# Whole-array attention scores, transposed root rows, grouped FFN squares and an earlier start in a decoder layer on eight cores

## The chip, the cores and the metric

One Trainium2 chip, all eight of its cores, one program on each. A core has TensorE (matrix products, which write to the eight PSUM banks of 128 x 512 float32), VectorE (DVE in the profile), ScalarE (ACT), GpSimd (POOL) and SyncE (SP, which here only issues transfers). The engines run their own instruction queues in order and wait for each other by semaphores. The metric is the time of one execution in device microseconds, that of the slowest core.

## The reference

One layer of a decoder for a prompt of 2048 tokens (and eight short decode sequences of 4 tokens with a paged cache of 2048 keys), D_MODEL 1024:

```python
q, k, v, u, vm = split_projection(rmsnorm(hp, norm_mix_g), w_in)     # 8 heads x 64; u, vm through GELU
z = einsum('bqhd,bkhd->bhqk', q, k) * 64 ** -0.5 + sb_bias           # stick-breaking attention
log_1mb = where(mask, log_sigmoid(-z), 0)
suffix = cumsum(log_1mb, axis=3, reverse=True) - log_1mb
a = where(mask, exp(log_sigmoid(z) + suffix), 0)                     # o_sb = a @ v
o_mlp = u * (tril(w_s) @ vm + b_s)                                   # chunks of 128 tokens, 8 groups
hp = hp + concat(rmsnorm(o_sb), rmsnorm(o_mlp)) @ w_out
gate, up = split(rmsnorm(hp) @ w_up)                                 # D_FF 2816
hp = hp + (gelu(causal_conv3(gate)) * up) @ w_down
hp = hp + sigmoid(rmsnorm(hp) @ w_ple_gate) * (p @ w_ple_proj)
y = rmsnorm(hp, final_norm_g)
```

All is float32. The outputs are y, the new keys and values, the last gate rows of the convolution and the decode rows of vm.

## The kernel before

Each core owns 256 tokens of the prompt and one decode sequence; activations lie with features on partitions and tokens on columns (264 columns: 2 halo, 256 own, 2 state, 4 decode). Each core computes the keys and values of all 2048 tokens itself, in eight tiles of 256, its own tile first.

**Split products.** Weights and activations are split into a high part (ScalarE copies, rounding to FP32R) and a low part (VectorE subtracts), and `split` makes each product of three FP32R matmuls: high-high, high-low, low-high (lines 682 to 684). Where a float32 operand is used directly, a matmul is two passes in the profile. A weight chunk is 128 x 1024; `high(n)` and `low(n)` make its two parts, SP's `load_w(n)` fetches it into the place of its low part. From the output projection on, chunks go round a ring of ten places (`RING`), and SP waits for the use of the chunk ten before.

**Order.** Every engine's work is written out by hand in one order. SP loads own tokens, the gain columns `cols`, then weights. TensorE makes K, V, Q, U, VM of the own tile (lines from 730), then runs 64 attention units (8 tiles of keys x 8 heads). Loop n of attention holds: `scores(n)` for even n, the first half of a projection piece for the next tile (in the last tile `mlp_half`, half as long), `turns(n - 2)` (four transposes of the weighted scores), the second half of the projection piece, small items on banks 2 and 7 (roots, halo and decode attention), and after even n `sums` (weights times values). ScalarE makes two sigmoids a unit, VectorE a scan (`scan`), GpSimd the product (`weigh`).

`scores(n)` makes two units at once, a pair of heads p in banks 0 and 1. The keys of head e lie with their high part in that head's 64 rows and the low part in the other 64; `q_hi` holds the query's high part twice, so a high product over 128 rows covers both. `q_lo` holds it once, so the low products take 64 rows, the two heads in the two halves of the array.

**Root rows.** The reciprocal root of each token's mean square is computed as a column by GpSimd; `root_row(t)` and `om_row` turn such a column into a row on all partitions by a float32 matmul with the identity.

**FFN.** `mean_of_squares(k)` sums the squares of the eight feature blocks by matmuls with a constant, while the first pair of gate and up chunks is multiplied (from k = 3 on, the last four behind it). `root(0)` on ScalarE takes the square root, `inverse(0)` on VectorE the reciprocal, and the order of VectorE there is: low parts of the second pair (UP0 + 2, UP0 + 3), `inverse(0)`, the halo factor, low parts UP0 + 4 to UP0 + 6, then `gate_in(0)`. TensorE waits before each chunk for its low part (`b_lo_done`).

## Time and profile before

| | |
|---|---|
| median of 3 runs | 655.97 us (655.86 to 656.02) |
| profiled execution | 655.43 us |
| span of its slowest core (core 4) | 653.9 us |
| spans of all cores | 649.5 to 653.9 us |
| TensorE busy, matmuls | 635.6 us (97%), 4785 instructions |
| VectorE, ScalarE, GpSimd busy | 435.6, 362.9, 253.9 us |

The profile is of one execution, read on its slowest core, which starts and ends within the time of the execution. Times in rows are microseconds from the span's start. In a timeline a row merges neighbouring instructions of one kind; its first figure is the first start, its second the time to the end of the last, and the bracket at its end is the engine's idle time before it and what ended that. Matmuls overlap, so their lengths add up to more than the time; the distance of their starts is what they cost.

### The profile page before, as it was taken

The numbers are of one execution on the slowest core, as the hardware profiler recorded it, in microseconds if no ns is written. First come the engines' busy times: TensorE is split into PE (matmuls) and PEld (weight loads), VectorE is DVE, ScalarE is ACT, GpSimd is POOL, SyncE is SP. The second block draws the span as 40 slices with busy tenths as digits, with TensorE's granted clock in tenths as the row PEclk, the third lists the DMA queues.
The fourth block names the chain that finished last, engine by engine and source line by source line (L and its number), as shares of the span: only waits on it lengthen the run. The fifth ranks groups of instructions, "written<-read, shape, count | busy, mean of one in ns | idle before, by whom it ended". The sixth has DMA issues, their size and how long they took to land.

```text
span 653.9 us, 14693 instructions; the slowest of 8 cores (649.5 to 653.9 us)
## 1 busy us (share of the span) xinstructions
PE 635.6 (97%) x4785; PEld 554.3 (85%) x4785; DVE 435.6 (67%) x706; ACT 362.9 (55%) x596; POOL 253.9 (39%) x421
## 2 busy tenths in 40 slices
PE   3999999999999999999999999999999999999995
PEld 3989787787876878768778787999999999999995
DVE  3568337638748478574856995789887788554563
ACT  4859256365454653736526676667655556444454
POOL 0111024457439468446634464425544443001110
PEclk9999999899999999999999999999999999999998
DMA  7955540052411515106132230585555555556402
GB/s 217 327 195 161 130 147 3 1 164 63 130 54 61 178 34 170 57 2 224 35 132 61 73 145 2 160 287 173 188 180 180 190 173 184 192 170 187 132 1 74
DMA packets 31457, 85.60 MB, mean 131 GB/s; under 512 B 3948, under 2 KB 12140, under 8 KB 31256
## 3 DMA queue, kind: packets, MB, share of 16 engines
q1 hardware_dynamic: 28824, 76.27, 36.9%
q0 software_dynamic: 2560, 8.39, 4.2%
q8 instruction: 41, 0.67, 0.4%
q14 instruction: 32, 0.26, 0.1%
HBM read 82.35 MB, written 2.30 MB: 129 GB/s over the span
## 4 chain that ended last, share of the span: by engine, by line
PE 96%; DMA 1%; ACT 1%; issue 1%; DVE 0%; SPq 0%; DVEq 0%; ACTq 0%
PE bank L682 25%; PE bank L684 24%; PE bank L683 24%; PE bank L900 5%; PE bank L885 4%; PE bank L839 4%; PE bank L837 3%; DMA w_land<-weights 1%; PE bank L924 1%; PE bank L910 1%; PE bank L935 1%; PE bank L964 1%; PE bank L725 1%; PE bank L1118 1%; PE bank L709 1%
## 5 line engine op out<-in xcount | busy, mean ns | idle before, releaser
L598 POOL TENSOR_TENSOR beta<-beta,rest 128x512 f32<-128x512 f32 x64 | 77.8, 1216 | 133.7 <-DVE rest L1687 127.4
L1687 DVE TENSOR_TENSOR_SCAN rest<-rest 128x256 f32<-128x256 f32 x128 | 92.0, 759 | 41.4 <-ACT rest L1360 38.5
L682 PE MATMUL bank<-hn_hi,b_hi 128*128 128x262 f32 (+1 forms) x416 | 119.2, 287 | 0.0
L684 PE MATMUL bank<-hn_hi,b_lo 128*128 128x262 f32 (+1 forms) x416 | 118.0, 284 | 0.0
L683 PE MATMUL bank<-hn_lo,b_hi 128*128 128x262 f32 (+1 forms) x416 | 117.8, 283 | 0.0
L1565 DVE TENSOR_TENSOR b_lo<-b_land,b_hi 128x1024 fp32r<-128x1024 f32 x84 | 101.9, 1233 | 15.1 <-ACT b_hi L1256 15.1
L682 PE MATMUL bank<-x_hi,w_hi 128*128 128x256 f32 (+1 forms) x256 | 77.7, 303 | 10.0 <-DVE w_lo L1559 10.0
L1256 ACT ACTIVATE b_hi<-b_land 128x1024 fp32r<-128x1024 f32 x84 | 83.8, 1047 | 0.0
L683 PEld LDWEIGHTS bank<-hn_lo,b_hi 128*128 128x128 f32 x416 | 78.5, 189 | 0.2
L682 PEld LDWEIGHTS bank<-hn_hi,b_hi 128*128 128x128 f32 x416 | 78.2, 188 | 0.4
L684 PEld LDWEIGHTS bank<-hn_hi,b_lo 128*128 128x128 f32 x416 | 78.1, 188 | 0.0
L683 PE MATMUL bank<-x_lo,w_hi 128*128 128x256 f32 (+1 forms) x256 | 73.4, 287 | 0.0
L684 PE MATMUL bank<-x_hi,w_lo 128*128 128x256 f32 (+1 forms) x256 | 73.4, 287 | 0.0
L682 PEld LDWEIGHTS bank<-x_hi,w_hi 128*128 128x128 f32 x256 | 49.9, 195 | 14.8 <-issue 14.8
L1360 ACT ACTIVATE rest<-bank,minus_bias 128x512 f32<-128x512 f32 x64 | 43.9, 686 | 32.0 <-PE bank L839 22.7
L682 PE MATMUL bank<-w_hi,x_hi 128*128 128x512 f32 x128 | 55.0, 430 | 0.0
L684 PE MATMUL bank<-w_hi,x_lo 128*128 128x512 f32 x128 | 51.0, 398 | 0.0
L683 PE MATMUL bank<-w_lo,x_hi 128*128 128x512 f32 x128 | 50.9, 398 | 0.0
L683 PE MATMUL bank<-f_lo,b_hi 128*128 128x262 f32 x176 | 50.0, 284 | 0.0
L683 PEld LDWEIGHTS bank<-x_lo,w_hi 128*128 128x128 f32 x256 | 50.0, 195 | 0.0
L682 PE MATMUL bank<-f_hi,b_hi 128*128 128x262 f32 x176 | 49.9, 283 | 0.0
L684 PE MATMUL bank<-f_hi,b_lo 128*128 128x262 f32 x176 | 49.8, 283 | 0.0
(294 smaller groups left out, 1498.6 us busy)
## 6 DMA issues: line engine op xcount, KB each, us to landing
b_land<-weights SPq DMA_DIRECT2D x84, 512.0 KB, 3.5
x_row<-x_rows SPq DMA_DIRECT2D x16, 512.0 KB, 8.9
x_land<-x_tiles SPq DMA_DIRECT2D x7, 1024.0 KB, 7.5
s_land<-weights SPq DMA_DIRECT2D x12, 512.0 KB, 9.0
w_land<-weights SPq DMA_DIRECT2D x7, 512.0 KB, 10.6
x_land<-x_own SPq DMA_DIRECT2D x4, 264.0 KB, 8.6
x_res<-x_own SPq DMA_DIRECT2D x1, 1056.0 KB, 5.0
y_out<-y_tok SPq DMA_DIRECT2D x2, 512.0 KB, 3.8
```

Source lines behind the costliest of these rows:

```text
L598: nc.gpsimd.tensor_tensor(beta[n % 3][:, :, :], beta[n % 3][:, :, :], rest[n % 3][:, :, 1:TILE + 1], ALU.mult).then_inc(weighed, 1)
L682: nc.tensor.matmul(out, stat_hi, mov_hi, start=first, stop=False)
L683: nc.tensor.matmul(out, stat_hi, mov_lo, start=False, stop=False)
L684: return nc.tensor.matmul(out, stat_lo, mov_hi, start=False, stop=last)
L837: nc.tensor.matmul(bank[e][:, columns], q_lo[rows, p, tokens], keys[j % 2][rows, p, e, :], start=True, stop=False, tile_position=(HD * e, 0))
L839: last = nc.tensor.matmul(bank[e][:, columns], q_hi[:, p, e, tokens], keys[j % 2][:, p, e, :], start=False, stop=j > 0)
L885: last = nc.tensor.transpose(bank[3][:, kb * TILE + i * P:kb * TILE + (i + 1) * P], beta[n % 3][:, i, kb * P:(kb + 1) * P], ident[:, :])
L900: last = nc.tensor.matmul(bank[4][HD * e:HD * e + HD, 0:TILE], v[j % 2][:, kb, (2 * p + e) * HD:(2 * p + e + 1) * HD], aT[(2 * q + e) % 3] ...
L1256: nc.scalar.activation(split_of(n)[0][:, :], land_of(n)[:, :], ACT.Copy).then_inc(b_hi_done, 1)
L1360: nc.scalar.activation(rest[n % 3][:, :, 0:TILE], z, ACT.Sigmoid, bias=minus_bias[:, head:head + 1], scale=-1.0).then_inc(rest_out, 1)
L1565: nc.vector.tensor_tensor(lo[:, :], land_of(n)[:, :], f32(hi[:, :]), ALU.subtract).then_inc(b_lo_done, 1)
L1687: nc.vector.tensor_tensor_scan(back, back, back, rest[n % 3][:, i, TILE:TILE + 1], ALU.mult, ALU.min).then_inc(scanned, 1)
```

## The change

It makes `scores(n)` one unit at a time, in bank n % 2, before the projection of every loop, with `q_lo` twice as large (the query's low part in both halves, four VectorE instructions instead of two) and all products 128 rows high. The full root rows and the mixer's row become transposes. The FFN's squares are summed in two rounds of four matmuls on groups of 32 columns (`add_squares`), behind k = 5 of the first pair and behind the second pair's gate chunk; ScalarE copies the sum out, and one matmul behind the second pair's up chunk makes the mean. ScalarE makes the high part of UP0 + 4 ahead of that root. Three chunks, UP0 + 2 to UP0 + 4, are loaded into buffers of the attention once its last unit is turned. The first transfer of own tokens and that of `cols` are issued by ScalarE instead of SP. TensorE multiplies constants 18 times before the first weights. Some semaphores are merged. The diff, cut:

```diff
+    spread = small("spread", [P, 32])
...
-    q_lo = at("q_lo", r_q + 2 * KB, [P, PAIRS, TILE], F32R)
+    q_lo = at("q_lo", r_q + 2 * KB, [P, PAIRS, 2, TILE], F32R)
...
+    early_land = [at(f"early_land{n}", r_u + n * KB, [P, CHUNK]) for n in range(3)]
...
+    EARLY = range(OUT0 + RING, OUT0 + RING + 3)
...
+        if n in EARLY:
+            return early_land[n - EARLY.start]
...
+    WARM = 18
...
-                    if n >= OUT0 + RING:
+                    if n >= OUT0 + RING and n not in EARLY:
                         sp.wait_ge(*used(n - RING))
...
-            sp.dma_start(x_land[0][:, 0:2, :], x_own[:, 0:2, :]).then_inc(x_own_landed[0], 16)
-            sp.dma_start(cols[:, :], columns).then_inc(cols_loaded, 16)
...
             sp.wait_ge(vm_done, 4)
-            sp.dma_start(vm_dec_out, vm_dec[:, :]).then_inc(vm_stored, 16)
+            sp.wait_ge(kv_stored, 16 * 4)
+            sp.dma_start(vm_dec_out, vm_dec[:, :]).then_inc(kv_stored, 16)
...
             sp.wait_ge(mlp_lo_done, PAIRS)
+            sp.wait_ge(late_loaded, 16)
...
+            sp.wait_ge(turned, UNITS)
+            sp.wait_ge(carried, UNITS)
             for n in range(OUT0 + 10, CHUNKS):
                 load_w(n)
...
+            nc.gpsimd.memset(spread[:, :], 1.0 / 32)
...
-                    last = nc.tensor.matmul(out[:, off + g * P:off + (g + 1) * P], rs_cols[:, first + g:first + g + 1].to_broadcast([P, P]), ident[:, :],
-                                            start=True, stop=True)
+                    last = nc.tensor.transpose(out[:, off + g * P:off + (g + 1) * P], rs_cols[:, first + g:first + g + 1].to_broadcast([P, P]), ident[:, :])
...
+            pe.wait_ge(filled, 1)
+            for _ in range(WARM):
+                nc.tensor.matmul(bank[7][:, 0:P], mean[:, :], mean[:, :], start=True, stop=True)
...
-                pe.wait_ge(*((vm_done, 2) if n == 0 else (z_out, n)))
-                pe.wait_ge(keys_lo, 4 * j + 2 * (p // 2) + 2)
+                pe.wait_ge(*((vm_done, n + 1) if n < 2 else (z_out, n - 1)))
+                pe.wait_ge(keys_lo, 4 * j + 2 * (p // 2) + e + 1)
                 for i in range(2):
-                    columns, tokens = slice(i * TILE, (i + 1) * TILE), slice(i * P, (i + 1) * P)
-                    for e in range(2):
-                        rows = slice(HD * e, HD * e + HD)
-                        nc.tensor.matmul(bank[e][:, columns], q_lo[rows, p, tokens], keys[j % 2][rows, p, e, :], start=True, stop=False, tile_position=(HD * e, 0))
-                    for e in range(2):
-                        last = nc.tensor.matmul(bank[e][:, columns], q_hi[:, p, e, tokens], keys[j % 2][:, p, e, :], start=False, stop=j > 0)
...
+                    out, tokens, held = z[:, i * TILE:(i + 1) * TILE], slice(i * P, (i + 1) * P), keys[j % 2][:, p, e, :]
+                    nc.tensor.matmul(out, q_hi[:, p, e, tokens], held, start=True, stop=False)
+                    last = nc.tensor.matmul(out, q_lo[:, p, e, tokens], held, start=False, stop=j > 0)
...
-                    last = nc.tensor.matmul(bank[7][:, a:b], om_cols[0:b - a, col:col + 1].to_broadcast([b - a, P]), ident[0:b - a, 0:b - a], start=True, stop=True)
+                    last = nc.tensor.transpose(bank[7][:, a:b], om_cols[0:b - a, col:col + 1].to_broadcast([b - a, P]), ident[0:b - a, 0:b - a])
...
-                if n < UNITS and n % 2 == 0:
+                if n < UNITS:
                     scores(n)
...
-            def mean_of_squares(k):
-                pe.wait_ge(h_sq, k + 1)
-                if k == 0:
+            def add_squares(half):
+
+                pe.wait_ge(h_sq, 4 * half + 4)
+                if half == 0:
                     pe.wait_ge(out_scaled, block_in(MAIN[3]) + 1)
-                if k == KD - 1:
-                    pe.wait_ge(out_scaled, KD)
-                last = nc.tensor.matmul(bank[MAIN[3]][:, 0:N], mean[:, :], sq[:, k, :], start=k == 0, stop=k == KD - 1)
-                if k == KD - 1:
-                    last.then_inc(h_mean, 1)
+                for c in range(4):
+                    row = 32 * c
+                    last = nc.tensor.matmul(bank[MAIN[3]][row:row + 32, 0:N], spread[:, :], sq[:, 4 * half + c, :], start=half == 0, stop=half == 1, tile_position=(0, row))
+                if half:
+                    last.then_inc(h_part, 1)
+
+            def mean_of_squares():
+                pe.wait_ge(h_part_out, 1)
+                pe.wait_ge(out_scaled, KD)
+                nc.tensor.matmul(bank[7][:, 0:N], mean[:, :], sq[:, 0, :], start=True, stop=True).then_inc(h_mean, 1)
...
-                if k >= 3:
-                    mean_of_squares(k - 3)
-            for k in range(KD - 3, KD):
-                mean_of_squares(k)
+                if k == 5:
+                    add_squares(0)
...
+                    if (j, side) == (1, 0):
+                        add_squares(1)
+                    elif (j, side) == (1, 1):
+                        mean_of_squares()
...
+                if n in EARLY:
+                    act.wait_ge(*used(n - RING))
...
+            act.dma_start(x_land[0][:, 0:2, :], x_own[:, 0:2, :]).then_inc(x_own_landed[0], 16)
+            act.dma_start(cols[:, :], columns).then_inc(cols_loaded, 16)
...
             high(UP0 + 2)
             high(UP0 + 3)
+            act.wait_ge(h_part, 1)
+            nc.scalar.activation(sq[:, 0, :], bank[MAIN[3]][:, 0:N], ACT.Copy).then_inc(h_part_out, 1)
+            high(UP0 + 4)
             root(0)
             bring_table(2, ACT.Gelu_apprx_tanh)
-            for n in range(UP0 + 4, UP0 + 8):
+            for n in range(UP0 + 5, UP0 + 8):
                 high(n)
...
-                dve.wait_ge(q_hi_done, 2 * e + 2)
-                nc.vector.tensor_tensor(q_lo[rows, :, :], q_all[rows, :, OWN0:OWN0 + OWN], f32(q_hi[rows, :, e, :]), ALU.subtract).then_inc(q_lo_done, 1)
+                for half in range(2):
+
+                    dve.wait_ge(q_hi_done, 2 * e + 2)
+                    nc.vector.tensor_tensor(q_lo[HD * half:HD * half + HD, :, e, :], q_all[rows, :, OWN0:OWN0 + OWN], f32(q_hi[rows, :, e, :]), ALU.subtract).then_inc(q_lo_done, 1)
```

## Rows read from the trace of the kernel before

**Rows 1.** The profile's page, chain of work that ended last: shares of the span by engine.
```profile
PE 96%; DMA 1%; ACT 1%; issue 1%; DVE 0%; SPq 0%; DVEq 0%; ACTq 0%
```

**Rows 2.** TensorE's waits over the whole span: total us, times, longest us.
```profile
PE bank L682 <- DVE w_lo L1559: 10.0, 2, 8.0
PE bank L885 <- ACT aT L1369: 0.9, 1, 0.9
```

**Rows 3.** Timeline of TensorE round a pair of score units: start us, us, instruction.
```profile
210.73 0.40 PE L684 MATMUL bank<-w_hi,x_lo 128*128 128x512 f32 x1
211.06 0.38 PE L837 MATMUL bank<-keys,q_lo 64*128 64x256 f32 x2
211.37 0.50 PE L839 MATMUL bank<-keys,q_hi 128*128 128x256 f32 x2
...
212.12 0.51 PE L839 MATMUL bank<-keys,q_hi 128*128 128x256 f32 x2
212.46 0.29 PE L682 MATMUL bank<-x_hi,w_hi 128*128 128x256 f32 x1
...
213.90 0.27 PE L885 MATMUL bank<-ident_sb,beta 128*128 128x128 f32 x1
```

**Rows 4.** Busy time by stretch, last tile: PE, PEld, DVE, ACT, POOL, clock, DMA.
```profile
373.00:401.00 28.00, 27.39 (x215) 21.89 (x213) 24.76 (x40) 18.32 (x31) 16.80 (x24) 1.00 0.25 87
```

**Rows 5.** Timeline of VectorE and TensorE round the low queries.
```profile
61.21 1.22 DVE L1647 TENSOR_TENSOR q_lo<-q_all,q_hi 64x1024 fp32r<-64x1024 f32 x1 [1.00 <-ACT q_hi L1329]
...
63.02 1.41 DVE L1559 SCALAR_TENSOR_TENSOR s_lo<-s_land,cols,s_hi 128x512 fp32r<-128x512 f32 x2
...
64.79 0.39 PE L682 MATMUL bank<-s_hi,x_hi 128*128 128x512 f32 x1
```

**Rows 6.** Timeline of TensorE: four transposes and the projection behind them.
```profile
209.13 0.60 PE L885 MATMUL bank<-ident_sb,beta 128*128 128x128 f32 x4
209.49 0.48 PE L682 MATMUL bank<-w_hi,x_hi 128*128 128x512 f32 x1
```

**Rows 7.** Timeline of TensorE: end of the mean of squares, second and third pair.
```profile
425.05 1.94 PE L1118 MATMUL bank<-sq,mean 128*128 128x264 f32 x8
426.63 0.48 PE L682 MATMUL bank<-hn_hi,b_hi 128*128 128x264 f32 x1
...
432.65 0.28 PE L682 MATMUL bank<-hn_hi,b_hi 128*128 128x264 f32 x1
```

**Rows 8.** Timeline of TensorE: scores of four key-page rounds on column groups.
```profile
185.15 1.93 PE L935 MATMUL bank<-pages,qm 128*32 128x256 f32 x32 [0.47 <-issue]
```

**Rows 9.** Timeline of VectorE at the start of the FFN.
```profile
423.81 2.36 DVE L1565 TENSOR_TENSOR b_lo<-b_land,b_hi 128x1024 fp32r<-128x1024 f32 x2 [0.77 <-ACT b_hi L1256]
427.67 1.80 DVE L1856 RECIPROCAL rs<-rs 128x264 f32<-128x264 f32 x1 [1.50 <-ACT rs L1466]
429.58 0.23 DVE L1869 TENSOR_SCALAR rs<-rs,consts_sb 128x2 f32<-128x2 f32 x1
430.13 3.50 DVE L1565 TENSOR_TENSOR b_lo<-b_land,b_hi 128x1024 fp32r<-128x1024 f32 x3 [0.33 <-ACT b_hi L1256]
...
438.88 0.42 DVE L1898 TENSOR_TENSOR temp<-bank,temp 128x262 f32<-128x262 f32 x1
```

**Rows 10.** Timeline of ScalarE at the start of the FFN.
```profile
422.67 1.99 ACT L1256 ACTIVATE b_hi<-b_land 128x1024 fp32r<-128x1024 f32 x2
427.08 0.48 ACT L1466 ACTIVATE rs<-bank,eps 128x264 f32<-128x264 f32 x1 [2.43 <-PE bank L1118]
```

**Rows 11.** The start: two SP issues and TensorE (timeline), then busy time by stretch.
```profile
1.06 0.39 SPq L437 DMA_DIRECT2D x_land<-x_own  x1
...
1.97 0.43 SPq L439 DMA_DIRECT2D w_land<-weights  x1
...
14.91 0.36 PE L682 MATMUL bank<-x_hi,w_hi 128*128 128x262 f32 x1 [2.01 <-DVE w_lo L1559]
...
16.00:20.00 4.00, 4.00 (x24) 4.00 (x24) 3.63 (x7) 3.52 (x6) 0.00 (x0) 0.65 1.01 325
```

More of the change, by code:

```diff
@@ L279, in build_program @@
     x_dec_made, dec_low_out = sems("x_dec_made dec_low_out")
-    kv_stored, vm_stored, stored = sems("kv_stored vm_stored stored")
-    state_zeroed, mlp_hi_done, mlp_lo_done, x_res_loaded, half_ready, half_added = sems(
-        "state_zeroed mlp_hi_done mlp_lo_done x_res_loaded half_ready half_added")
+    kv_stored, stored = sems("kv_stored stored")
+    state_zeroed, mlp_hi_done, mlp_lo_done, half_ready, half_added = sems(
+        "state_zeroed mlp_hi_done mlp_lo_done half_ready half_added")
     sb_hi_done, sb_lo_done, sb_root, mix_inv, out_ready, out_scaled = sems(
@@ L608, in key_page @@
                     pool.wait_ge(mixed_ready, 2)
-                    pool.wait_ge(vm_stored, 16)
+                    pool.wait_ge(kv_stored, 16 * 5)
                 if k == 8:
@@ L825, in scores @@
             def scores(n):
-                j, p, _ = unit(n)
+                j, p, e = unit(n)
+                z = bank[n % 2]
                 if n == 0:
-                    pe.wait_ge(q_lo_done, 2)
+                    pe.wait_ge(q_lo_done, 4)
                     pe.wait_ge(far_made, 1)
-                pe.wait_ge(*((vm_done, 2) if n == 0 else (z_out, n)))
-                pe.wait_ge(keys_lo, 4 * j + 2 * (p // 2) + 2)
+                pe.wait_ge(*((vm_done, n + 1) if n < 2 else (z_out, n - 1)))
+                pe.wait_ge(keys_lo, 4 * j + 2 * (p // 2) + e + 1)
                 for i in range(2):
-                    columns, tokens = slice(i * TILE, (i + 1) * TILE), slice(i * P, (i + 1) * P)
-                    for e in range(2):
-                        rows = slice(HD * e, HD * e + HD)
-                        nc.tensor.matmul(bank[e][:, columns], q_lo[rows, p, tokens], keys[j % 2][rows, p, e, :], start=True, stop=False, tile_position=(HD * e, 0))
-                    for e in range(2):
-                        last = nc.tensor.matmul(bank[e][:, columns], q_hi[:, p, e, tokens], keys[j % 2][:, p, e, :], start=False, stop=j > 0)
-                        if j == 0:
-                            masked = columns if i == 0 else slice(TILE + P, 2 * TILE)
-                            last = nc.tensor.matmul(bank[e][:, masked], ident_b[:, :], far_b[:, 0:TILE - i * P], start=False, stop=True)
-                        if i == 1:
-                            last.then_inc(z_ready, 1)
+                    out, tokens, held = z[:, i * TILE:(i + 1) * TILE], slice(i * P, (i + 1) * P), keys[j % 2][:, p, e, :]
+                    nc.tensor.matmul(out, q_hi[:, p, e, tokens], held, start=True, stop=False)
+                    last = nc.tensor.matmul(out, q_lo[:, p, e, tokens], held, start=False, stop=j > 0)
+                    if j == 0:
+                        masked = slice(0, TILE) if i == 0 else slice(P, TILE)
+                        last = nc.tensor.matmul(out[:, masked], ident_b[:, :], far_b[:, 0:TILE - i * P], start=False, stop=True)
+                last.then_inc(z_ready, 1)
             def wait_bank_5_6(g):
@@ L1465, in root @@
                 act.wait_ge(h_mean, which + 1)
-                nc.scalar.activation(rs[:, :], bank[7 if which else MAIN[3]][:, 0:N], ACT.Sqrt, bias=eps[:, :]).then_inc(h_root, 1)
+                nc.scalar.activation(rs[:, :], bank[7][:, 0:N], ACT.Sqrt, bias=eps[:, :]).then_inc(h_root, 1)
             for mt in range(KD):
@@ L1668, in merge_chunk @@
                 dve.wait_ge(mixer_loaded, 16 * 2)
-                dve.wait_ge(q_lo_done, 2)
+                dve.wait_ge(q_lo_done, 4)
                 dve.wait_ge(few_q_set, 3)
```

13 lines of the change are left out of this document (6 added, 7 removed).

## The prediction

> **What bounds the kernel now.** I read the chain of work that ended last first, because it says which engine's instructions, laid end to end, make the span [rows 1]: TensorE is on it for nearly all of it, so a change is worth what it adds to or takes from TensorE's own stream, and nothing that ScalarE, VectorE or GpSimd do counts until TensorE waits for it. Then TensorE's waits [rows 2]: 10.0 us while the first weights come in, 0.9 us at the end of attention, and nothing longer. In between it never waits, so there the price of a product is the distance between starts, not its "busy" time, since matmuls overlap. So third I read starts in the timeline, round one pair of score units [rows 3]. The reader is to see there that the projection products that follow, 256 columns each, start 0.12 us apart (12 of them from 212.46 to 213.90), and that the score products of the same width do not.
>
> **Scores on whole arrays.** Now a pair of heads costs four low products (64 rows, two heads side by side in the array) and four high products (128 rows). From the first low product to the projection that follows it takes 212.46 - 211.06 = 1.40 us [rows 3]. Ahead of it the last 512-column projection holds TensorE for 0.33 us (210.73 to 211.06), where 512 columns at 0.12 us per 256 are 0.24: another 0.09. So a pair costs 1.49 us. The rows also say where it goes: two low products start together and yet 0.31 us pass until the first high one, and this happens again in the second half, ahead of 212.12. I read 0.19 us each time as a change between a half-height and a whole array, not as work. After the change all eight products are 128 rows high like the projections round them: 8 x 0.12 = 0.96 us. Gain 0.53 a pair, 32 pairs: 17.0 us. The first tile's pairs carry mask products as well; their number stays, so they get the same 0.53. The bounds of the unseen price, a whole-array product of this kind in such a run: 0.12 (the projections) and 0.22 (from the first high product of one half to that of the next it is 0.75; less the 0.31 of the low ones that leaves 0.44 for two high products). I take 0.12, since the last high product is followed by a projection at 0.12.
>
> A pair is also split: odd units' scores come one loop later. Their sigmoid on ScalarE, scan on VectorE and weighing on GpSimd then have the two loops that even units have today without TensorE waiting. The exception is the last tile, where a loop holds half the projection work: VectorE is busy 24.8 of 28.0 us there [rows 4]. Four pairs would shorten that stretch by 2.1 us to 25.9, and VectorE with its hand-overs will not quite follow. I give back 0.7 (0 to 2.1). Scores: -16.3.
>
> **The low queries** are made twice as large: two more VectorE instructions of 1.22 us [rows 5] ahead of the low part of the first value-mixing chunk. That one started at 63.02 and its first half was done 0.75 us later, at 63.77; TensorE used it at 64.79. VectorE sat idle 1.00 us ahead of 61.21, which takes up part of the 2.4 us: the half is done at about 65.15. With a hand-over of 0.1 TensorE waits about 0.45 us (0 to 1.4, when the idle time can't be used): +0.45.
>
> **Rows of roots by transposes.** A float32 product is two passes, a transpose one. Four transposes of 128 columns hold the stream 0.36 us (209.13 to 209.49) [rows 6], 0.09 each; a float32 pass of 264 columns takes 0.22 (below), so one of 128 takes 0.11, and I use that. Eight root rows lose two passes each: 8 x 0.22 = 1.76. The mixer's row loses four, two of them of a few columns: 0.3 (0.2 to 0.5). Together -2.1. The three small products of the first row stay as they are.
>
> **FFN squares on column groups.** Today eight products of two passes, 0.22 us a pass (eight of them start from 425.05 on and the next product at 426.63: 7 x 0.22 and 0.03) [rows 7]: 3.5 us. After: two rounds of four products side by side on 32 columns, and one product over the sum. Four rounds of key-page scores on column groups took 1.93 [rows 8], 0.48 a round, and I add 0.25 for changing mode and back: 2 x 0.73 + 0.44 = 1.9. Taken alone that is -1.6. But it is moved. The mean now follows the second pair's up side, two chunks later, and VectorE's order is not changed: the low part of the third pair's gate chunk stays behind the reciprocal of the root. TensorE wants exactly that chunk next. In full: the second pair's gate chunk can't start before its low part is ready, at 425.0 (two instructions from 423.81, 1.18 each) [rows 9], so of the time won 1.5 us are used (425.1 against 426.63) and TensorE idles some 0.8. A chunk is 24 products, (432.65 - 426.63) / 2 = 3.0 with its first gap, 2.92 without. 425.1 + 2.92 + 0.73 + 2.92 = 431.7: mean, second pass at 431.9. From the last pass to ScalarE's root it is 0.48 today (425.05 + 7 x 0.22 = 426.6, to 427.08) [rows 10], root to reciprocal 0.59, reciprocal to the halo factor 1.91, that and a hand-over 0.33, then the low part 1.2 and a hand-over of 0.11 to TensorE: 4.6. So the third pair starts at 436.6 instead of 432.65: +4.0 (3 to 5). The cover that is gone is the second pair's 5.8 us of products. Late next would be the fourth pair's up chunk, which needs the first product of gate and up to be taken out: that ended 5.7 us after the three low parts (433.63 to 439.30) [rows 9], now 438.9 + 5.7 = 444.6, and TensorE comes to it at 436.6 + 8.8 = 445.4. So one stall, not two. ScalarE's new copy (0.4) stands in its idle time before the root.
>
> The stall leaves TensorE idle for 4.4 us. At the start a wait of 2.01 us on this core was followed by a granted clock of 0.65 from 16 to 20 us [rows 11]: 0.35 x 4 = 1.4 us of clock and a little in the stretch before, some 1.7 us lost to the lower of the two levels (1.2 GHz). I expect that once here: +1.7 (0 to 1.7). The Trainium skill ("TensorE: Matmul & The Clock Gate", Part 1) says that idle time takes the clock back to half; by that rule the trace agrees.
>
> **Three chunks land early** in the attention's buffers, for which SP waits for the last transposes and carries. ScalarE did not wait for these chunks (its high part followed at once at 422.67 [rows 10]), so they gain nothing; they only allow one more high part ahead of the root, which spares VectorE the 0.33 that it waited for it ahead of 430.13 [rows 9] (left out of the 4.6 above). Cost nothing: they stand where SP has nothing else to issue. The merged semaphores and waits on SP (value rows, residual) are for transfers that landed long before.
>
> **Start.** Two transfers move from SP's queue to ScalarE's; the first weights are issued 0.91 us earlier (1.06 instead of 1.97) [rows 11]. The second chunk gates TensorE at 14.91, and its transfer shares the engines with all that is in flight, so between 0 and 0.9; I take 0.5. The 36 passes on constants run in the first wait of 8.0 us [rows 2]: 4.0 us at 0.11, 8 at half clock; what runs over is covered by the wait of 2.01 before the second chunk. They raise the clock early, but the products that gain by it wait for the second chunk after. They may or may not spare this core the slow stretch behind 14.91 (1.7): 0.3. Start -0.8 (-2.5 to 0).
>
> **Sum**, against the profiled execution's 655.43 us (span 653.9): -16.3 + 0.45 - 2.1 + 4.0 + 1.7 - 0.8 = -13.0, 642.4. The median of the runs shown, 655.97, stands 0.5 above it: **642.9 us**. Chance 0.55, between 640.5 and 645.5.
>
> **Rivals.** *The clock holds* through the stall, and at the start: 1.7 and up to 1.4 less, about 640. For it: TensorE is busy right up to the gap; against: 2.0 us were enough once. 0.20.
> *Attention turns to another engine*: the odd units' later sigmoids make VectorE and ScalarE set the loop and half of the 16.3 is lost: 651.1. For: in-order queues; against: today's even units. 0.12.
> *Half-height products were worth it* (the other side). If the 0.19 us twice a pair and the slow high products belong to loading these queries and stay, the pair keeps its 1.49 and the low products, no longer side by side, add 2 x 0.12: +0.24 x 32 = +7.7 instead of -16.3, so 666.9. It decides from 0.19 us per product on (1.49 / 8). Against it: the last high product passes at 0.12. 0.05. The Trainium skill ("TensorEngine Tiling (Array Packing)", Theoretical Speedup) gives two row tiles up to twice the rate, which speaks against this change; its Key Properties say that changing the mode drains the engine, and the 0.31 us of the trace agree with that.
> *The squares do what they are meant to*: something I overlook lets the third pair go on, no stall and no clock loss, 1.6 gained: 635.6. Against: one queue's order. 0.05. The rest, 0.03, is outside all of them.
>
> Range 638 to 649: the forecast, most of the first rival, and the near part of the second. What a measurement of this kernel can tell from no change is about 0.2%, 1.3 us. Only the third rival is slower: faster 0.94, same 0.01, slower 0.05.
>
> **What would show it.** Right: score products 0.12 apart with no 0.31 before the high ones; root rows of two passes; in TensorE's waits a new row of 4 to 5 us for the low part of an FFN chunk, one only, with a lower granted clock behind it; first weights issued near 1.1 us. Wrong: score products near 0.22, or new waits of TensorE in attention (on weighing or on turned results), or no wait in the FFN.

## The result, and the profile after

The changed kernel takes 648.11 us in the median against 655.91 for the kernel before: ratio 0.9878, 95% interval 0.9859 to 0.9898. It is faster, by 1.2%, and inside the range (638 to 649), but 5.2 us above the 642.9 that was forecast and outside the 640.5 to 645.5 that had the chance of 0.55: 7.8 us arrived of the expected 13. In some runs of several kernels pairs of cores had a lower granted clock, 0.81 for some 160 us from the FFN on where a trace shows it; the ratios leave such runs out, and where every run of a kernel has it, only stages ahead of it or cores without it are read here.

TensorE's waits, core 3 of the profiled execution of the changed kernel (who waited, for whom: total us, times, longest us), the view of [rows 2]:

```profile
PE bank L691 <- DVE b_lo L1588: 5.2, 2, 4.5
PE bank L691 <- DVE w_lo L1582: 2.8, 1, 2.8
PE bank L741 <- POOL carry L539: 1.8, 1, 1.8
PE bank L893 <- DVE aT L1717: 1.5, 3, 0.7
PE bank L893 <- ACT aT L1389: 0.9, 1, 0.9
PE bank L691 <- DVE s_lo L1582: 0.9, 1, 0.9
PE bank L943 <- issue: 0.5, 1, 0.5
PE bank L932 <- ACT halo_aT L1410: 0.4, 1, 0.4
```

Before, TensorE waited only at the start and once for `aT`. Now there is the FFN stall (first row) and three waits that did not exist: on VectorE's copies of turned results (`aT`), on a streamed low part (`s_lo`, behind the low queries) and on the halo.

The chain of work that ended last, shares by engine, which answers [rows 1]: VectorE is now on it.

```profile
PE 83%; DVE 6%; issue 5%; ACT 2%; DMA 2%; POOL 1%; DVEq 0%; ACTq 0%; POOLq 0%; SPq 0%
```

One unit's scores in TensorE's timeline (start us, us, instruction), which answers [rows 3]: four whole-array products 0.12 apart, and the projection 0.12 behind the last. A pair costs 0.96, as forecast, not 1.49.

```profile
204.69 0.40 PE L693 MATMUL bank<-w_hi,x_lo 128*128 128x512 f32 x1
204.92 0.28 PE L847 MATMUL bank<-keys,q_hi 128*128 128x256 f32 x1
205.04 0.28 PE L848 MATMUL bank<-keys,q_lo 128*128 128x256 f32 x1
205.16 0.28 PE L847 MATMUL bank<-keys,q_hi 128*128 128x256 f32 x1
205.28 0.28 PE L848 MATMUL bank<-keys,q_lo 128*128 128x256 f32 x1
205.40 0.28 PE L691 MATMUL bank<-x_hi,w_hi 128*128 128x256 f32 x1
```

Two microseconds later the new wait, in the timeline of all engines:

```profile
204.61 2.13 DVE L1711 TENSOR_TENSOR_SCAN rest<-rest 128x256 f32<-128x256 f32 x2 [0.90 <-POOL rest L602]
...
206.66 0.66 DVE L1717 COPY aT<-bank 128x512 f32<-128x512 f32 x1
207.47 0.63 PE L893 MATMUL bank<-ident_sb,beta 128*128 128x128 f32 x4 [0.49 <-DVE aT L1717]
```

VectorE's copy of a turned unit comes only when two scans are through, and TensorE, done with its projection products (the last began at 206.70), waits until 207.47 for it.

The FFN, which answers [rows 7, 9, 10]: TensorE, ScalarE and VectorE in order of time, then busy time by stretch (PE, PEld, DVE, ACT, POOL, clock, DMA).

```profile
418.67 0.61 PE L1134 MATMUL bank<-sq,mean 128*128 128x264 f32 x2
419.38 0.48 ACT L1486 ACTIVATE rs<-bank,eps 128x264 f32<-128x264 f32 x1 [2.18 <-PE bank L1134]
419.96 1.80 DVE L1880 RECIPROCAL rs<-rs 128x264 f32<-128x264 f32 x1 [7.08 <-ACT rs L1486]
421.87 0.23 DVE L1893 TENSOR_SCALAR rs<-rs,consts_sb 128x2 f32<-128x2 f32 x1
422.27 1.23 DVE L1588 TENSOR_TENSOR b_lo<-early_land,b_hi 128x1024 fp32r<-128x1024 f32 x1 [0.17 <-DVE rs L1893]
423.75 0.52 PE L691 MATMUL bank<-hn_hi,b_hi 128*128 128x264 f32 x1 [4.47 <-DVE b_lo L1588]
```

```profile
423.00:425.00 2.00, 1.25 (x6) 1.28 (x7) 2.00 (x3) 1.21 (x2) 0.00 (x0) 0.70 0.00 0
425.00:427.00 2.00, 2.00 (x11) 2.00 (x11) 1.17 (x3) 0.60 (x1) 0.42 (x3) 0.50 0.00 0
427.00:429.00 2.00, 2.00 (x18) 2.00 (x18) 1.87 (x5) 0.33 (x1) 0.35 (x1) 0.95 0.04 8
```

VectorE has been idle for 7.08 us when the root arrives; the low part that TensorE wants next is queued behind the reciprocal. TensorE idles 4.47 us, and behind that the granted clock is at the lower of its two levels (1.2 GHz).

The low queries and the start, core 3, which answer [rows 5, 11]:

```profile
1.06 0.39 SPq L444 DMA_DIRECT2D w_land<-weights  x1
1.80 6.91 PE L741 MATMUL bank<-mean 128*128 128x128 f32 x36 [1.80 <-POOL carry L539]
9.27 0.64 ACT L1319 ACTIVATE x_hi<-x_land 128x528 fp32r<-128x528 f32 x1 [5.73 <-DMA cols<-columns]
11.53 0.56 PE L691 MATMUL bank<-x_hi,w_hi 128*128 128x262 f32 x1 [2.82 <-DVE w_lo L1582]
...
58.16 2.47 DVE L1671 TENSOR_TENSOR q_lo<-q_all,q_hi 64x1024 fp32r<-64x1024 f32 x2 [1.03 <-ACT q_hi L1349]
62.10 2.47 DVE L1671 TENSOR_TENSOR q_lo<-q_all,q_hi 64x1024 fp32r<-64x1024 f32 x2
65.17 1.41 DVE L1582 SCALAR_TENSOR_TENSOR s_lo<-s_land,cols,s_hi 128x512 fp32r<-128x512 f32 x2
66.28 0.48 PE L691 MATMUL bank<-s_hi,x_hi 128*128 128x512 f32 x1 [0.85 <-DVE s_lo L1582]
```

The weights are issued at 1.06 as forecast, but the two transfers on ScalarE's queue land late, and TensorE's first weight product starts at 11.53 (7.98 on core 4 before).

**Stages.** Since the cores of one execution differ by up to 5 us, the comparison is made by stages, in means over the eight cores of each profiled execution (us, from starts of TensorE's products; "full clock" are the cores that show no half clock inside attention). Kernels of the experiments are in the table too.

| kernel | to the first product of `u` | from there to the first score | attention | attention, full clock | FFN up to the embedding's projection |
|---|---|---|---|---|---|
| before | 51.9 | 32.5 | 315.1 | 314.5 | 131.6 |
| changed | 51.8 | 33.4 | 301.1 | 299.4 | 137.7 |
| scores_only | 53.2 | 33.8 | 301.9 | 300.7 to 301.3 | 131.6 |
| pairs_together | 51.9 | 33.3 | 298.6 | 297.7 to 298.1 | not read |
| squares_only | 53.2 | 32.5 | 315.4 | 314.4 | 138.3 |
| ffn_order | 51.7 | 33.5 | 300.9 | 299.9 to 301.2 | 131.8 |
| bare_ffn_order | 51.7 | 33.3 | 300.3 | 299.3 to 300.0 | 131.9 |
| scores_mended | 53.5 | 32.4 | 300.5 | 299.2 to 299.4 | 131.6 |
| two_parts | 52.9 | 32.2 | 298.9 | 297.6 to 298.3 | 131.6 |
| combined | 51.9 | 32.2 | 298.7 | 297.7 to 297.8 | 131.5 |

The remaining stages are equal within 0.6 us where no core has the 0.81 (attention's end to FFN 15.5 everywhere). Between the two profiled executions the mean span falls from 651.7 to 644.1, by 7.6: start -0.2, queries +0.9, attention -14.0, FFN +6.0, tail -0.3. Each ratio below is to runs of the kernel before on the same chip.

### The profile page after: what moved, and what is told of

The parts are those of the page before. It is cut to its first block, busy times and chain, and to the rows that moved or that the text cites. A ratio compares the mean times of both kernels' runs of the same rounds, so it can differ in the third digit from the quotient of the medians.

```text
span 646.4 us, 14799 instructions; the slowest of 8 cores (641.4 to 646.4 us)
## 1 busy us (share of the span) xinstructions
PE 625.4 (97%) x4803; PEld 559.0 (86%) x4803; DVE 440.8 (68%) x708; ACT 363.5 (56%) x597; POOL 258.1 (40%) x422
## 4 chain that ended last, share of the span: by engine, by line
PE 83%; DVE 6%; issue 5%; ACT 2%; DMA 2%; POOL 1%; DVEq 0%; ACTq 0%; POOLq 0%; SPq 0%
PE bank L691 22%; PE bank L693 21%; PE bank L692 21%; PE bank L908 4%; PE bank L893 4%; PE bank L847 3%; DVE rest L1711 2%; PE bank L848 2%; DMA cols<-columns 1%; DVE keys L1622 1%; PE bank L932 1%; DMA s_land<-weights 1%; PE bank L943 1%; DVE aT L1717 1%; PE bank L972 1%
## 5 line engine op out<-in xcount | busy, mean ns | idle before, releaser
L1711 DVE TENSOR_TENSOR_SCAN rest<-rest 128x256 f32<-128x256 f32 x128 | 97.3, 801 | 45.6 <-ACT rest L1380 41.9
L1588 DVE TENSOR_TENSOR b_lo<-b_land,b_hi 128x1024 fp32r<-128x1024 f32 x81 | 98.5, 1234 | 14.0 <-ACT b_hi L1273 14.0
L1380 ACT ACTIVATE rest<-bank,minus_bias 128x512 f32<-128x512 f32 x64 | 44.1, 688 | 72.6 <-PE bank L848 52.9
L1273 ACT ACTIVATE b_hi<-b_land 128x1024 fp32r<-128x1024 f32 x81 | 80.9, 1047 | 0.0
L691 PE MATMUL bank<-x_hi,w_hi 128*128 128x256 f32 (+1 forms) x256 | 76.1, 297 | 2.8 <-DVE w_lo L1582 2.8
L691 PE MATMUL bank<-w_hi,x_hi 128*128 128x512 f32 x128 | 53.6, 419 | 0.0
L672 POOL COPY last_rows<-temp 128x2 f32<-128x2 f32 x22 | 22.1, 1006 | 76.7 <-DVE temp L1906 76.7
```

The costliest lines, as they stand in the source:

```text
L672: nc.gpsimd.tensor_copy(last_rows[:, j, 0, :], gate_t[j % 3][:, OWN0 + OWN - 2:OWN0 + OWN])
L691: nc.tensor.matmul(out, stat_hi, mov_hi, start=first, stop=False)
L1273: nc.scalar.activation(split_of(n)[0][:, :], land_of(n)[:, :], ACT.Copy).then_inc(b_hi_done, 1)
L1380: nc.scalar.activation(rest[n % 3][:, :, 0:TILE], z, ACT.Sigmoid, bias=minus_bias[:, head:head + 1], scale=-1.0).then_inc(rest_out, 1)
L1588: nc.vector.tensor_tensor(lo[:, :], land_of(n)[:, :], f32(hi[:, :]), ALU.subtract).then_inc(b_lo_done, 1)
L1711: nc.vector.tensor_tensor_scan(back, back, back, rest[n % 3][:, i, TILE:TILE + 1], ALU.mult, ALU.min).then_inc(scanned, 1)
```

## The experiments

**scores_only**: the kernel before with the scores' part alone.

```diff
-    q_lo = at("q_lo", r_q + 2 * KB, [P, PAIRS, TILE], F32R)
+    q_lo = at("q_lo", r_q + 2 * KB, [P, PAIRS, 2, TILE], F32R)
...
-                if n < UNITS and n % 2 == 0:
+                if n < UNITS:
                     scores(n)
```

> The kernel before with the scores' part alone: whole-array low products, one unit a loop, low queries twice as large. Theory (a pair of heads gains 0.51 to 0.53 us, and some 3 of the 17 come back as short waits of TensorE on turned results and on the low queries): 655.9 - 13 to - 14, 642 to 643, ratio 0.979 to 0.981, with the new waits on VectorE's turned results (some 1.5 us) and on the low parts of the streamed weights (0.9) in this kernel too. Rival (the missing 3 us of the attention stage come from elsewhere, the early start of TensorE's clock or the transfers): the full 16.3 of the prediction, 639.6, ratio 0.975, and no new waits in attention.

Measured: 644.33 against 655.72, ratio 0.9825 (0.9812 to 0.9837). The waits are there without any other part of the change; TensorE's waits, core 2:

```profile
PE bank L881 <- DVE aT L1690: 1.1, 3, 0.5
PE bank L881 <- ACT aT L1365: 0.9, 1, 0.9
PE bank L682 <- DVE s_lo L1555: 0.8, 1, 0.8
```

The part is worth 11.4 us, a little less than the 13 to 14 expected; in attention 13.5 of 17.0 arrive at full clock. The rival, the full 16.3, falls.

**pairs_together**: the changed kernel, both units of a pair scored in the even loop.

```diff
-                if n < UNITS:
+                if n < UNITS and n % 2 == 0:
                     scores(n)
+                    scores(n + 1)
```

> The changed kernel with both units of a pair scored in the even loop again, as in the kernel before, each on the whole array. Theory (attention's new short waits come from the odd units' scores coming one loop later, so that their sigmoid, scan, weighing and turned copy are late): the waits on turned results (1.5 us on VectorE, 0.9 on ScalarE, core 3) shrink to what the kernel before had (0.9) and the last tile loses less: 2 to 3 us faster than the changed kernel, 645 to 646, ratio 0.984 to 0.985. Rival (the waits come from the loops being shorter by a quarter of a microsecond each, with VectorE and ScalarE unchanged): the same time as the changed kernel within 0.2%, waits of the same sum. Second rival (the second unit's scores now wait for its bank): 0.1 to 0.3 us a pair, 3 to 10 us slower.

Measured: 661.67 against 655.72 (1.0089, 1.0072 to 1.0107), and this number says nothing of the edit: four of the eight profiled cores were granted 0.81 in the FFN. Attention, ahead of it, is 297.7 to 298.1 at full clock, 1.3 to 1.7 less than in the changed kernel, and the waits are the kernel before's again but for 0.2 (core 0):

```profile
PE bank L893 <- ACT aT L1390: 0.9, 1, 0.9
...
PE bank L893 <- DVE aT L1718: 0.2, 1, 0.2
```

So one unit a loop is what costs the waits. The theory's 2 to 3 us were 1.7. Both rivals fall: the waits are not those of the shorter loops, and none is for the bank.

**squares_only**: the kernel before with the FFN squares' part alone.

```diff
-                if k >= 3:
-                    mean_of_squares(k - 3)
+                if k == 5:
+                    add_squares(0)
...
+                    if (j, side) == (1, 0):
+                        add_squares(1)
+                    elif (j, side) == (1, 1):
+                        mean_of_squares()
```

> The kernel before with the FFN squares' part alone (column groups, the mean two chunks later, the copy on ScalarE, and the counters that it shares with transfers). By the prediction's terms: +4.0 for the stall and +1.7 for the half clock behind it, 661.6, ratio 1.0087; TensorE's wait on the low part 4 to 5 us, third pair 5.7 to 6 us later than in the kernel before. If the stall also brings the 0.81 clock of the FFN on this chip, the cores that have it are 15 us longer still, 672 to 677 (ratio 1.025 to 1.032), and this in a kernel that has none of the other parts. If it belongs to the faster scores instead, no core here shows it.

Measured: 662.87 against 655.74, ratio 1.0097 (1.008 to 1.0115). The FFN stage goes from 131.6 to 138.3, and the wait is that of the changed kernel (core 1):

```profile
PE bank L685 <- DVE b_lo L1578: 5.2, 2, 4.5
```

The part makes the kernel some 6.5 us slower by itself. The profiled execution shows no 0.81, so this stall does not always bring it. But in two of the five runs, without a trace, pairs of cores have a mean granted clock of 0.94 to 0.95 and end at 674.2 to 674.9, some 15 us later, as the expectation put it for a stall that brings the 0.81. So the faster scores seem not to be needed for it.

**ffn_order**: the changed kernel, high and low parts of three more chunks ahead of the root.

```diff
             high(UP0 + 3)
+            high(UP0 + 4)
+            high(UP0 + 5)
+            high(UP0 + 6)
             act.wait_ge(h_part, 1)
...
             low(UP0 + 3)
+            low(UP0 + 4)
+            low(UP0 + 5)
+            low(UP0 + 6)
             inverse(0)
```

> The changed kernel, with the high and low parts of the FFN chunks five, six and seven (the third pair's gate and up side, the fourth pair's gate side) made ahead of the root of the FFN's mean instead of behind it, on ScalarE and on VectorE. Theory (the stall in the FFN is VectorE's order alone: the low part waits behind the reciprocal): TensorE's wait of 4.5 us is gone, the half clock behind it with it (3.41 us at half, 1.5 lost), and nothing takes its place; the distance from the start of the second pair to that of the third goes from 11.8 to about 6.1 us and the next one from 7.4 to 5.8: 7 us of stage, 5.8 of it against the kernel before; 648.1 - 7.2 = 641, ratio 0.977 to 0.979. Rival A (the root's chain is needed soon anyway: what is taken out of the gate product is late for the fourth pair): 2 to 4 us of wait come back one pair later, on VectorE's product in the gate or on ScalarE's gelu: 644 to 646, ratio 0.982 to 0.985. Rival B (the clock falls here whether or not TensorE idles): stall gone, half clock stays, about 642.6.

Measured: 641.53 against 655.72, ratio 0.9786 (0.9773 to 0.9799). No half clock is left in the FFN and no wait over 0.8, so both rivals fall; TensorE's waits there, core 4:

```profile
PE bank L691 <- DVE b_lo L1590: 0.7, 1, 0.7
PE bank L691 <- DVE temp L1925: 0.2, 1, 0.2
```

The stage is 131.8: 5.8 of the 6.0 are back, and it stays 0.2 above the kernel before. The order ahead of the root, on VectorE with the high parts that ScalarE makes for it, was nearly the whole loss, and without the stall the squares gain nothing.

**start_sp**: the changed kernel with the two transfers back at the head of SP's queue.

```diff
+            sp.dma_start(x_land[0][:, 0:2, :], x_own[:, 0:2, :]).then_inc(x_own_landed[0], 16)
+            sp.dma_start(cols[:, :], columns).then_inc(cols_loaded, 16)
             sp.dma_start(w_land[0][:, 0:BANK], weights[0, :, 0:BANK]).then_inc(k0_landed, 16)
...
-            act.dma_start(x_land[0][:, 0:2, :], x_own[:, 0:2, :]).then_inc(x_own_landed[0], 16)
-            act.dma_start(cols[:, :], columns).then_inc(cols_loaded, 16)
```

> The changed kernel with the two moved transfers (a quarter of the own columns, the table of columns) put back at the head of SyncE's queue; the 36 passes on constants stay. Theory (on ScalarE's queue these two land late because all sixteen engines already hold packets of the weights): ScalarE's first activation goes back from 9.27 to about 4.6 us, TensorE's first weight product from 9.3-11.5 to about 8.0-8.7 (as soon as the constants' passes end at 7.8 to 8.7), the second chunk's as before at 13 to 15, and the stretch up to the first scores is 1 to 2 us shorter on the slowest core: 646.5 to 647, ratio 0.9855 to 0.987. Rival A (the passes on constants themselves are what delays, by holding TensorE until 8.7): first product no earlier than 8.7, less than 0.5 us gained, ratio 0.987 to 0.988. Rival B (the second chunk's transfer gates, and gets later by the 0.9 us that the weights lose): no change or up to 0.9 us slower.

Measured: 663.87 against 655.72 (1.0127, 1.0112 to 1.0141), again with 0.81 in the FFN, on six of the eight profiled cores. Its start can be read in the timeline of core 4:

```profile
4.35 0.64 ACT L1319 ACTIVATE x_hi<-x_land 128x528 fp32r<-128x528 f32 x1 [1.11 <-DMA cols<-columns]
...
12.80 0.36 PE L693 MATMUL bank<-x_hi,w_hi 128*128 128x262 f32 x1 [1.48 <-DVE w_lo L1582]
```

Two spans show what the clock does (us, mean granted clock):

```profile
core 3: 660.3 us, clock 0.944
core 4: 641.4 us, clock 0.992
```

The first product is at 8.0 in the mean again (10.4 in the changed kernel): ScalarE's queue is what made it late. It costs nothing: the second chunk comes at 14.1 in the mean here, 14.4 in the changed kernel and 14.4 before, and `u` starts at 52.0 against 51.8. The theory's 1 to 2 us on the slowest core did not show; the second rival's "no change" fits.

**changed_again**: the changed kernel itself, with no edit.

> The changed kernel itself, unaltered, on the same chip and against the same runs of the kernel before as the three kernels beside it. It settles what a granted clock of 0.81 over 160 us of the FFN, seen on six cores of the kernel with the two transfers put back and on four of the one with pairs scored together, has to do with those two edits. Theory (it belongs to the stall in the FFN, which the changed kernel has too): several cores show 0.81 from about 430 us in some of these runs, and each such core is 15 to 20 us longer, 660 to 665. Rival (it belongs to the two edits): no core below 0.985, 648 again.

Measured: 662.1 in the median of seven runs, 646.52 in the one in which every core's mean granted clock was 0.987 or more. Cores 4 and 0 of one profiled execution, from 440 to 580 us (columns as above):

```profile
440.00:580.00 140.00, 140.00 (x1041) 140.00 (x1040) 98.43 (x159) 72.18 (x113) 48.81 (x73) 0.81 0.54 163
...
440.00:580.00 140.00, 140.00 (x1159) 140.00 (x1158) 105.90 (x169) 77.71 (x123) 50.72 (x75) 1.00 0.59 182
```

So the 0.81 needs neither the edit of start_sp nor that of pairs_together: the changed kernel has it too. Whether those edits make it more frequent is not shown: by the mean clock of a core (0.94 to 0.95) it is on up to all eight cores in runs of those two kernels and on at most four here, but this is another chip.

**bare_ffn_order**: ffn_order without the passes on constants and without early landing.

```diff
-    EARLY = range(OUT0 + RING, OUT0 + RING + 3)
+    EARLY = range(0)
...
-    WARM = 18
+    WARM = 0
```

> The kernel with the FFN's order mended (641.5), without the 36 passes on constants at the start and without the early landing of the three FFN chunks. Theory (both are worth nothing: the second chunk's transfer gates TensorE at 13 to 15 us with or without them, and ScalarE does not wait for the three chunks): 641.5 within 0.2%, ratio 0.977 to 0.980; first product at half clock again (0.66 us apart for three passes against 0.36), the start of the low-query stage at the same time in the mean over the cores within 0.3 us. Rival (the passes spare slow stretches of the clock): 1 to 2 us slower, ratio 0.980 to 0.982. Second rival (the three chunks come late for the low parts that now run ahead of the root): a wait of TensorE of 1 to 3 us at the second or third pair.

Measured: 641.8 against 655.74, ratio 0.9786 (0.9772 to 0.98): the same as with them. Early landing is worth nothing, and neither are the passes once the transfers are moved.

**scores_mended**: scores_only with pairs scored together and half of the low queries made later.

```diff
+            low_queries(0)
+            low_in(U0 + 3)
...
             low_in(VM0 + 3)
+            low_queries(1)
             root_row_out(1)
```

> The kernel before with the scores' part alone, both units of a pair scored in the even loop, and half of the low queries made behind the low parts of the value-mixing chunks. Theory (the whole-array products are worth 0.53 us a pair, and what the scores' part alone lacks, 644.3 us, lies in one unit a loop and in the low queries): attention 298.5 to 299.5 us where the clock stays high (314.5 in the kernel before, 300.7 to 301.3 with one unit a loop), queries to scores 32.5 as before, so 655.7 - 15.5 = 640, ratio 0.975 to 0.977. Rival (the shorter loops keep the waits): 642 to 644, ratio 0.979 to 0.982.

Measured: 643.25 against 656.64, ratio 0.9794 (0.9777 to 0.981). The stages are as the theory said (299.2 to 299.4 at full clock, 32.4), the time is not: it lies in the rival's range. The profiled slowest core (642.6) started its scores at 86.3 and spent 304.5 in attention; cores 0, 2, 5 and 7 end at 636.9 to 637.9. Half clock comes in two places there, the second behind a wait of 2.5 us for the halo's weighted scores, which stand in ScalarE's queue behind a row of `x` whose transfer landed late (core 1):

```profile
PE bank L920 <- ACT halo_aT L1387: 2.5, 1, 2.5
```

The other four runs, with slowest cores of 640.3 to 641.4, have no trace; what takes the gain back in them stays open.

**two_parts**: scores_mended with the roots' rows by transposes; squares, early chunks and start are those of the kernel before.

```diff
-                    last = nc.tensor.matmul(out[:, off + g * P:off + (g + 1) * P], rs_cols[:, first + g:first + g + 1].to_broadcast([P, P]), ident[:, :],
-                                            start=True, stop=True)
+                    last = nc.tensor.transpose(out[:, off + g * P:off + (g + 1) * P], rs_cols[:, first + g:first + g + 1].to_broadcast([P, P]), ident[:, :])
```

> The kernel beside it with the roots' rows by transposes too; the FFN's squares, the early chunks and the start are those of the kernel before. Theory (roots are worth their 2.1 us; squares, early chunks, moved transfers and the passes on constants are worth nothing once the FFN's stall is gone): 1.8 to 2.1 us less than the kernel beside it, 638 and within 0.2% of the kernel with everything mended (637.2), ratio 0.972 to 0.974. Rival (the squares or the start do help when nothing stalls): 639.5 or more, ratio 0.975 and up.

Measured: 639.68 against 656.64, ratio 0.9736 (0.9721 to 0.975). Attention at full clock is 1.6 less than in scores_mended (299.2 to 297.6) and the queries' stage 0.2: the roots give 1.8 in those two stages. The ratio is where the theory put it, the time where the rival did, on a chip on which the kernel before is 0.9 us slower; and against scores_mended the time fell by 3.6, not 1.8 to 2.1, of which the two stages account for 1.8. Two parts of five make a kernel that is faster than the changed one. But `u` starts at 52.9 here and at 51.9 in combined; the start seems to be worth something after all.

**combined**: the changed kernel with the edits of ffn_order, pairs_together and scores_mended, and the high and low part of the FFN's chunk three (UP0 + 2) made earlier.

```diff
+            high(UP0 + 2)
             for mt in range(KD):
                 high_h(0, mt)
-            high(UP0 + 2)
...
+            low(UP0 + 2)
             low_h(0, KD - 2)
             low_h(0, KD - 1)
-            low(UP0 + 2)
```

> The changed kernel with four orders mended: high and low parts of FFN chunks five to seven ahead of the root; both units of a pair scored in the even loop; half of the low queries made behind the low parts of the value-mixing chunks; the high and low part of FFN chunk three made before the last normalised columns. Theory (each cost is a wait of its own): against the kernel with the FFN's order mended alone (641.5), 1.7 us less in attention (317 us stage 297.8 instead of 299.4 to 301.6), 0.85 less from the query products to the first scores (32.5 instead of 33.4), 0.9 less in the first pair of the FFN: 638, ratio 0.972 to 0.974, and no 0.81 clock, as there is no stall. Rival (the gains overlap or turn into other waits, so the half or less stays): 640 to 641, ratio 0.976 to 0.977. Rival for the clock (0.81 belongs to scoring pairs together): some cores below 0.95 and 650 to 655.

Measured: 637.24 against 655.74, ratio 0.972 (0.9708 to 0.9733), the lowest ratio of all (though its interval overlaps that of two_parts), and faster than both kernels. Every core of its profile is granted 1.00 through the FFN. TensorE's waits behind the start, core 0:

```profile
PE bank L893 <- ACT aT L1390: 0.9, 1, 0.9
PE bank L718 <- POOL rs_cols L574: 0.8, 1, 0.8
PE bank L691 <- DVE hn_lo L1880: 0.5, 1, 0.5
PE bank L943 <- issue: 0.5, 1, 0.5
```

Against the changed kernel's stages, pairs together give 1.7, the late low queries 1.2, the FFN's order 5.8 and chunk three's earlier parts 0.4. The last were to give 0.9: the new wait for `hn_lo`, 0.5, accounts for the rest.

## Why the prediction was right or wrong, step by step

**Scores, -16.3: the step that failed.** The price of a pair was right, 0.96 after 1.49. Wrong was the sentence that a split pair has "the two loops that even units have today without TensorE waiting", and with it the 0.7 given back. At full clock attention fell by 15.0 with the roots' 1.6 in it, where 17.0 - 0.7 + 1.6 = 17.9 were forecast. 17.0 + 1.6 - 15.0 = 3.6 us were given back, not 0.7: 1.7 by the odd units' copies, as pairs_together and combined show by undoing the split (0.5 to 0.7 each in the fourth, fifth and last tile of keys), and 1.9 that stay with the split undone. Of these, 0.8 are in the last tile, where four pairs save 1.3 instead of 2.1 (28.2 to 26.9 us from its first score to the first product behind attention); the other seven tiles save 1.7 to 2.2 each in scores_mended, together 1.0 less than forecast, and why stays open. The forecast looked only at VectorE's busy share in the last tile [rows 4] and not at what stands ahead of a copy in its queue in all other loops. It is the second rival, attention turning to another engine, at a fifth of its price (1.7 of 8.2); the prediction had named new waits on turned results as a sign of being wrong, and they are there. Another 1.0 was lost in the mean, which lies 1.6 above full clock against 0.6. Half clock inside attention, on five cores of eight against three, makes 0.7 of it. The other 0.3 is the wait for the halo, 0.4 to 1.5 us on cores 3, 4 and 6: ScalarE makes the halo's weighted scores only behind a row of `x` whose transfer lands late. Core 6:

```profile
294.73 1.06 ACT L1284 ACTIVATE x_row<-x_row 128x1024 f32<-128x1024 f32 x1 [5.66 <-DMA x_row<-x_rows]
...
296.40 0.65 PE L932 MATMUL bank<-v,halo_aT 128*32 128x128 f32 x16 [1.47 <-ACT halo_aT L1410]
```

One core of squares_only has this wait too (0.35), so the faster scores are not needed for it.

**Low queries, +0.45: mis-sized, +1.1.** The stage before the first score grew by 0.9, with 0.2 gained in it by a root row; the mixing chunk itself came 1.1 later. Of the idle 1.00 ahead of the second half [rows 5] not all could be used (it now stands ahead of the first), and the low part was done at about 65.9, 0.4 ahead of TensorE's start, where 0.1 was counted. Half of these queries is first needed 20 us later; made later, they cost nothing (scores_mended, combined).

**Roots, -2.1: right**, 1.8 measured in two stages; the first row and its 0.2 lie outside them.

**Squares, +4.0, and clock, +1.7: right.** The third pair started 4.4 later, counted from the first FFN product; TensorE idled 4.47 where 4.4 were forecast; one pair further the half clock had cost another 1.5 to 1.6 on seven cores. Together 6.0, and 6.0 on average in the changed kernel. squares_only shows that the part alone brings it and ffn_order that the order ahead of the root is the cause. The fourth rival, no stall and 1.6 gained, falls doubly: mended, the stage is 0.2 longer than before. The second pair starts 1.4 sooner, but a round of squares and the mean now stand behind its gate and up side (0.9), and delays of 0.2 and 0.5 follow (the trace shows a wait, of 0.2, only for the second).

**Clock.** The first rival, a clock that holds, falls: half clock behind the stall on all eight cores of the changed kernel's profile, and on none of ffn_order's. The Trainium skill ("TensorE: Matmul & The Clock Gate", Part 1) has idle time throttle the engine; the traces of this stall agree.

**Half-height products.** The third rival falls: whole-array products passed at 0.12, and the kernel is faster. The 0.19 that was read twice a pair from [rows 3] as the price of a change between half-height and whole arrays is 0.38 of the 0.53 that a pair saves; no run measures that change by itself.

**Early chunks, 0: right** (bare_ffn_order).

**Start, -0.8: about right in size, not in its workings.** The two profiled executions alone show 0.2. Over more profiles: `u` starts at 51.9, 53.2, 53.2, 53.5 and 52.9 with the old start (52.9 in the mean), and at 51.8, 51.7, 51.6, 51.9 and 51.9 with the new one (51.8, the changed kernel twice), so 1.1 us. The second chunk is not earlier, as was thought (14.6 and 14.5 in the mean over the same profiles); the moved transfers alone (51.7) and the passes alone (52.0) did as well, on one profile each. What is saved comes behind the second chunk, 0.7 of it before the third (17.6 against 18.4); by what, is not shown.

**The total.** Against the terms of the sum, in means over the cores of the two profiled executions: attention +3.9, queries +0.6, start with the first root row +0.8, FFN +0.3, tail -0.3, together 5.3 of the 5.4 between -13.0 and -7.6. The time is inside the range, by 0.9 us, only because the range took in the near part of the second rival.

## What to carry to other kernels

A price per product can be read from one gap in the timeline and held here to 0.01 us; what it brings is decided by the queues of the engines that feed and empty TensorE, so list, for each loop, what stands ahead of the copy that TensorE waits for. When a reduction is moved later, everything queued behind its result moves too: make first what does not need it (5.8 us here, in six lines). Parts of one change are worth timing apart: of these five, two carried most of the gain, one the loss.

## What the runs showed of the hardware that was not expected

- A granted clock of 0.81, between the two levels, for most of the FFN: on two, four and six of the eight cores in the profiles of changed_again, pairs_together and start_sp, always on pairs of neighbouring cores (0 and 1, 2 and 3, 4 and 5, 6 and 7), beginning 7.5 to 14.3 us behind the end of the FFN stall. Such a core takes some 16 us longer from the FFN on, 12.4 of them up to the embedding's projection. None of the profiles without the stall shows it (the kernel before and six others); the first of the changed kernel and that of squares_only, which have the stall, do not either. In runs without a trace cores with the same mean clock (0.94 to 0.95) are seen in squares_only, and once in bare_ffn_order (cores 4 and 5), which has no stall. So the stall is not enough, and it is not shown to be needed; what decides stays open. The Trainium skill ("TensorE: Matmul & The Clock Gate", Part 1) knows 13/16 as a peak-current limit on a whole die that holds while the load lasts; the level agrees, but here pairs of cores had it, and it ended at 591 to 593 us with the products still running.
- Half clock inside attention comes, but for one place, behind the same products: the mixer's mean, 16 products of one column each (32 passes, 2.15 us, TensorE never idle). On 50 of the 96 cores of the twelve profiles the granted clock falls 0.0 to 1.7 us behind the start of the last of them; on the other 46 the same products run and it holds. The one other place is the wait of 2.5 us in scores_mended. Core 3 of the changed kernel (timeline, then busy time by stretch as above):

```profile
120.39 2.31 PE L995 MATMUL bank<-mean,sq_mlp 128*128 128x1 f32 x32
...
123.00:127.00 4.00, 4.00 (x19) 2.86 (x16) 1.59 (x4) 1.27 (x2) 0.47 (x3) 0.57 0.00 0
```

- Side by side is not cheaper here: two half-height products and what follows until the next product took 0.31, two products on the whole array 0.24.
- With two transfers at the head of ScalarE's queue ScalarE could start only at 7.0 to 9.8 us (two profiles of the changed kernel), with them at the head of SP's at 4.0 to 4.9 (start_sp), though nothing else stands ahead of them in either.
